# Hybrid gMLP, pooling and expert layer: another order of loads and first tiles in the prologue

## The diff under test

SyncE loads all eight modulation chunks and then the v weights, in four parts of 1 MB in place of two of 2 MB, with token tile 2 behind the first part. Tiles 0 and 1 are normalized and turned between the modulation products (behind the fifth and the seventh chunk), tile 0 into a spare part of bank 7. The high and low parts of the v weights, which were partly made between the modulation chunks, are now all made afterwards; the low parts of rows 3 and 6 on GpSimd. The products of tile 1 with the first four weight rows stand between the two halves of tile 0's, and the third turn stands before the rest of tile 1's. ScalarE copies the conditioning vector before, and issues its eight small loads behind the normalization of tile 1. The three counters `m0_made`, `m1_made` and `m2_made` become one, an unused one goes, and the output weights are loaded in four parts too; these edits are left out of the diff except for one.

```diff

+        XS_AT = 64
+
+        WV_DVE, WV_POOL = (0, 1, 2, 4, 5, 7), (3, 6)
+        WV_LOW = (w_lo_k, 1), (w_lo_k, 2), (w_lo_k, 3), (w_lo_pool, 1), (w_lo_k, 4), (w_lo_k, 5), (w_lo_pool, 2), (w_lo_k, 6)
+        NLOW = len(WV_DVE)
         R_G1, R_B2, R_A2, R_G2 = range(4)
...
             x_tile(1, 1, 0, False)
-
-            def wv_half(a):
-                k = a * KD // 2
-                sp.dma_start(wv_raw[:, k:k + KD // 2, :], w_in_k[:, k:k + KD // 2, AW:2 * AW]
-                             ).then_inc(w_in_rows[a], 16)
-
-            wv_half(0)
             for n in range(4, NADA_V):
                 ada_chunk(n, n % 4, adaV)
-            wv_half(1)
+
+            def wv_quarter(a):
+                k = a * KD // 4
+                sp.dma_start(wv_raw[:, k:k + KD // 4, :], w_in_k[:, k:k + KD // 4, AW:2 * AW]
+                             ).then_inc(w_in_rows[a], 16)
+
+            wv_quarter(0)
+            x_tile(2, 0, 1, False)
+            for a in range(1, 4):
+                wv_quarter(a)

             def step(q, par, half, looped):
-                if looped or q < NQ:
+                if looped or 2 < q < NQ:
                     x_tile(q, par, half, looped)
...
             sp.wait_ge(ada_mm, NADA_V + NADA_F)
-            for a in range(2):
-                k = a * KD // 2
-                sp.dma_start(wo_raw[:, k:k + KD // 2, :], w_out[0].rearrange("(k p) n -> p k n", p=P)[
-                    :, k:k + KD // 2, :]).then_inc(w_in_rows[a], 16)
+            for a in range(4):
+                k = a * KD // 4
+                sp.dma_start(wo_raw[:, k:k + KD // 4, :], w_out[0].rearrange("(k p) n -> p k n", p=P)[
+                    :, k:k + KD // 4, :]).then_inc(w_in_rows[a], 16)
             f_over(sp)
...

+            def wv_low_of(k):
+                wait_apart(pool, w_hi_k, k + 1, pool_passed)
+                pool.tensor_tensor(wv_lo[:, k, :], wv_raw[:, k, :], wv_hi[:, k, :].bitcast(F32),
+                                   ALU.subtract).then_inc(w_lo_pool, 1)
+
             x_root(0, 0, False)
-            run_steps(pool, step, 0, NQ + 2, 4, 8)
+            x_root(1, 1, False)
+            wv_low_of(WV_POOL[0])
+            keep_h(0, 0, False)
+            wv_low_of(WV_POOL[1])
+            x_root(2, 0, False)
+            keep_h(1, 1, False)
+            run_steps(pool, step, 2, NQ + 2, 4, 8)

...

-            def wv_high(first):
-                for k in range(first, first + KD // 2):
-                    act.wait_ge(w_in_rows[k // (KD // 2)], 16)
+            def wv_high(first, last):
+                for k in range(first, last):
+                    act.wait_ge(w_in_rows[k // (KD // 4)], 16)
                     act.activation(wv_hi[:, k, :], wv_raw[:, k, :], ACT.Copy).then_inc(w_hi_k, 1)

+            act.wait_ge(consts, 3)
+            act.wait_ge(pre_cp, 1)
+            act.activation(c_high[:, :, 0:NC], cT[:, :, :], ACT.Copy)
+            act.activation(c_split[:, :, 0:NC], cT[:, :, :], ACT.Copy).then_inc(c_hi_made, 1)
             x_norm(0, 0, 0, False)
-            wv_high(0)
-            act.wait_ge(consts, 3)
+            x_norm(1, 1, 0, False)
             act.dma_start(wr[:, :, 0:NGR], w_router_grp[0].rearrange("(p k) g -> p k g", k=KD)).then_inc(later_in, 16)
...
                 act.dma_start(w00[:, :], w_spatial[:, :, 0, 0].to_broadcast([NS, HD])).then_inc(later_in, 16)
-            act.wait_ge(pre_cp, 1)
-            act.activation(c_high[:, :, 0:NC], cT[:, :, :], ACT.Copy)
-            act.activation(c_split[:, :, 0:NC], cT[:, :, :], ACT.Copy).then_inc(c_hi_made, 1)

...

-            step(0, 0, 0, False)
-            wv_high(KD // 2)
-            run_steps(act, step, 1, NQ + 1, 4, 8)
+            wv_high(0, 2)
+            h_high(0, 0, False)
+            wv_high(2, 4)
+            h_high(1, 1, False)
+            wv_high(4, KD)
+            x_norm(2, 0, 1, False)
+            run_steps(act, step, 2, NQ + 1, 4, 8)
             high(0, 0, 0, 0)
...
                 row_chunk(n)
-                if n >= 3 and n < 7:
-                    wv_low(n - 3)
             dve.wait_ge(mod_tr, NADA_V)
...
                 sl = slice(0, NS) if sample else slice(PRM, PRM + 1)
-                ps = banks(0, 2)[:, 0:KD * cols].rearrange("p (k n) -> p k n", n=cols)
+                ps = (PS[:, 7, XS_AT:XS_AT + KD * NS] if sample else banks(0, 2)).rearrange("p (k n) -> p k n", n=cols)
                 wait(dve, xT_made, q + 1)
...

-            step(0, 0, 0, False)
-            for k in range(KD // 2, KD):
+            h_of(0, 0, False)
+            wv_low(0)
+            h_low(0, 0, False)
+            h_of(1, 1, False)
+            wv_low(1)
+            wv_low(2)
+            h_low(1, 1, False)
+            for k in WV_DVE[3:]:
                 wv_low(k)
             dve.wait_ge(later_in, LATER)
-            run_steps(dve, step, 1, NQ + 1, 4, 8)
+            run_steps(dve, step, 2, NQ + 1, 4, 8)

...
                                   bsb[:, bass.ds(q, 1), :].to_broadcast([P, NT, P]), ALU.add
-                                  ).then_inc(m0_made, 1)
-                dve.wait_ge(m0_made, q + 1)
+                                  ).then_inc(gated, 1)
+                dve.wait_ge(gated, q * 3 + 1)
                 dve.wait_ge(u_made, q + 1)
                 dve.scalar_tensor_tensor(m0[:, :], m0[:, :], 0.5, u[:, :], ALU.mult, ALU.mult
-                                         ).then_inc(m1_made, 1)
-
-                dve.wait_ge(m1_made, q + 1)
+                                         ).then_inc(gated, 1)
+
+                dve.wait_ge(gated, q * 3 + 2)
                 dve.wait_ge(ta_made, q + 1)
                 dve.scalar_tensor_tensor(m0[:, :], ta[:, :], 1.0, m0[:, :], ALU.add, ALU.mult
-                                         ).then_inc(m2_made, 1)
+                                         ).then_inc(gated, 1)
                 if looped or q + 1 < HD:
...
             def x_turn(q, looped):
-                rows = NS if not looped and q == 0 else P
+                sample = not looped and q == 0
+                rows = NS if sample else P
+
+                to = PS[:, 7, XS_AT:XS_AT + KD * NS] if sample else banks(0, 2)
                 wait(pe, x_normed, q + 1)
-                wait(pe, h_scaled, q)
+                if looped or q >= 2:
+                    wait(pe, h_scaled, q)
                 for k in range(KD):
-                    mm = pe.transpose(banks(0, 2)[:, k * rows:(k + 1) * rows], xn[0:rows, k * P:(k + 1) * P],
+                    mm = pe.transpose(to[:, k * rows:(k + 1) * rows], xn[0:rows, k * P:(k + 1) * P],
                                       ident[0:rows, 0:rows])
...

-                        pe.wait_ge(w_lo_k, k + 1)
+                        pe.wait_ge(*WV_LOW[k])
                     for j, (a, b) in enumerate(((ht_hi, wv_hi), (ht_hi, wv_lo), (ht_lo, wv_hi))):
...
                     turn_rows(n - 1)
+                if n == 4:
+                    x_turn(0, False)
+                if n == 6:
+                    x_turn(1, False)
             turn_rows(NADA_V - 1)
-            x_turn(0, False)

...
                 v_products(0, 0, False, half, range(KD // 2))
-            x_turn(1, False)
+            pe.wait_ge(ht_lo_made, 2)
+            for half in range(2):
+                v_products(1, 1, False, half, range(KD // 2))
             v_products(0, 0, False, 0, range(KD // 2, KD))
             v_products(0, 0, False, 1, range(KD // 2, KD)).then_inc(v_mm, 1)
-            run_steps(pe, step, 2, NQ + 1, 4, 8)
+            x_turn(2, False)
+            v_products(1, 1, False, 0, range(KD // 2, KD))
+            v_products(1, 1, False, 1, range(KD // 2, KD)).then_inc(v_mm, 1)
+            run_steps(pe, step, 3, NQ + 1, 4, 8)

```

More of the change, by code:

```diff
@@ L359, in trunk_step @@
         eid_made = sem("eid_made")
-        wts_made = sem("wts_made")
         route = sem("route")
@@ L423, in trunk_step @@
         hT_kept = sem("hT_kept")
-        w_in_rows = sems("w_in_rows", 2)
+        w_in_rows = sems("w_in_rows", 4)
         w_hi_k = sem("w_hi_k")
         w_lo_k = sem("w_lo_k")
+        w_lo_pool = sem("w_lo_pool")
         v_mm = sem("v_mm")
@@ L456, in trunk_step @@
         yb_mm = sem("yb_mm")
-        m0_made = sem("m0_made")
-        m1_made = sem("m1_made")
-        m2_made = sem("m2_made")
+        gated = sem("gated")
         yb1_made = sem("yb1_made")
@@ L1070, in f_step @@
                 act.wait_ge(blk_mm, q * 3 + (NG + 1))
-                wait(act, m1_made, q)
+                wait(act, gated, q * 3 - 1)
                 act.activation(in_thirds(u[:, :]), thirds(par), ACT.Gelu_apprx_tanh).then_inc(u_made, 1)
@@ L1078, in f_step @@
                 act.wait_ge(blk_mm, q * 3 + (NG + 2))
-                wait(act, m2_made, q)
+                wait(act, gated, q * 3)
                 act.wait_ge(spare_read, q + 1)
@@ L1143, in _ @@
                 for k in range(KD):
-                    act.wait_ge(w_in_rows[k // (KD // 2)], 32)
```

(10 more changed lines are left out.)

## What the kernel has to compute

```python
mod = einsum("bd,de->be", silu(c), w_ada) + b_ada            # 9 rows x 6144
sh1, sc1, gt1, sh2, sc2, gt2 = split(mod, 6)
h = rms_norm(x, g_pre_mix) * (1 + sc1) + sh1                 # 1032 tokens x 1024
z = einsum("btd,dk->btk", h, w_in)                           # u, v, p, ga, gb
v = layer_norm(gelu(v), ln_v_g, ln_v_b)
y_a = gelu(u) * chunk_mix(v, w_spatial, b_spatial)
merged = sigmoid(ga) * y_a + sigmoid(gb) * pool_mix(p)
x = x + gt1 * rms_norm(merged @ w_out, g_post_mix)
# then a hierarchical mixture of 32 experts, and a last residual
```

## Where the time went without the edit

| | |
|---|---|
| time, median of 3 (lowest to highest) | 988.62 us (988.6 to 989.27) |
| span of the profiled execution | 987.7 us |
| TensorE busy (matmuls) | 860.5 us, 87% |
| TensorE weight loads | 747.0 us, 76% |
| VectorE busy | 443.0 us, 45% |
| ScalarE busy | 267.7 us, 27% |
| GpSimd busy | 174.0 us, 18% |
| from HBM and to it | 147.97 MB and 34.42 MB |

### Profiler output for the unedited kernel

The page is one execution under the profiler, slowest core; times in us unless marked ns, Lnnn a source line. Parts: engine busy times, 40 slices in busy tenths (PEclk is TensorE's granted clock), DMA queues, the critical chain, the costliest instruction groups (busy, mean ns, idle before and its releaser), DMA issues. The chain is left out here.

```text
span 987.7 us, 14037 instructions
## 1 busy us (share of the span) xinstructions
PE 860.5 (87%) x5215; PEld 747.0 (76%) x5215; DVE 443.0 (45%) x740; ACT 267.7 (27%) x360; POOL 174.0 (18%) x264
## 2 busy tenths in 40 slices
PE   7889999999999999999998799895359999999500
PEld 3368889998999999999998487784358888888400
DVE  0367785564252442514423667787601111111175
ACT  2343322313133121322212324232012222222252
POOL 1023330000000000000000211212323333333132
PEclk9999999999999999999999899997569999999855
DMA  9901226506615154251522644423569899982184
GB/s 319 318 3 65 85 78 197 175 2 181 187 53 151 61 157 140 66 164 46 149 81 111 199 169 153 128 72 142 213 240 329 335 333 345 349 305 74 58 316 181
DMA packets 111743, 166.17 MB, mean 168 GB/s; under 512 B 12504, under 2 KB 84280, under 8 KB 110648
## 3 DMA queue, kind: packets, MB, share of 16 engines
q1 hardware_dynamic: 96471, 138.64, 42.1%
q0 software_dynamic: 11264, 21.58, 5.9%
q10 hardware_dynamic: 3960, 5.33, 1.7%
HBM read 147.97 MB, written 34.42 MB: 185 GB/s over the span
## 5 line engine op out<-in xcount | busy, mean ns | idle before, releaser
L1818 PE MATMUL PS<-hT_hi,w_hi 128*128 128x344 f32 x672 | 146.7, 326 | 0.0
L1818 PE MATMUL PS<-hT_lo,w_hi 128*128 128x344 f32 x672 | 142.7, 320 | 0.0
L1818 PE MATMUL PS<-hT_hi,w_lo 128*128 128x344 f32 x672 | 141.6, 319 | 0.0
L2012 PEld LDWEIGHTS PS<-hgT,wgu 128*128 128x128 f32 x1024 | 120.6, 194 | 16.6 <-issue 13.9
L2012 PE MATMUL PS<-hgT,wgu 128*128 128x128 f32 x1024 | 121.1, 277 | 1.6 <-DVE hgT L1673 1.6
L1818 PEld LDWEIGHTS PS<-hT_hi,w_hi 128*128 128x128 f32 x672 | 112.3, 188 | 3.4 <-issue 3.4
L1818 PEld LDWEIGHTS PS<-hT_lo,w_hi 128*128 128x128 f32 x672 | 113.6, 189 | 0.0
L1818 PEld LDWEIGHTS PS<-hT_hi,w_lo 128*128 128x128 f32 x672 | 111.9, 188 | 0.0
L1673 DVE COPY hgT<-PS 128x512 f32<-128x512 f32 x32 | 22.1, 692 | 169.8 <-PE PS L2005 169.8
L1347 DVE TENSOR_TENSOR w_lo<-wraw,w_hi 128x1024 fp32r<-128x1024 f32 x28 | 34.2, 1222 | 85.5 <-ACT w_hi L1032 85.4
L1941 PE MATMUL PS<-wo_hi,mt_hi 128*128 128x512 f32 (+1 forms) x144 | 59.7, 415 | 8.7 <-DVE mt_lo L1504 8.7
(11 more groups left out here) (221 smaller groups left out, 1287.4 us busy)
## 6 DMA issues: line engine op xcount, KB each, us to landing
ada_raw<-in_w_ada_dram SPq DMA_DIRECT2D x16, 1024.0 KB, 7.4
wgu<-in_w_exp_gate_dram SPq DMA_DIRECT2D x32, 512.0 KB, 5.0
wgu<-in_w_exp_up_dram SPq DMA_DIRECT2D x32, 512.0 KB, 10.1
wd<-in_w_exp_down_dram SPq DMA_DIRECT2D x32, 512.0 KB, 10.6
wraw<-in_w_in_dram SPq DMA_DIRECT2D x28, 512.0 KB, 7.9
adaV<-in_w_ada_dram SPq DMA_DIRECT2D x8, 1024.0 KB, 12.4
yg<-expert_outs SPq DMA_DIRECT2D x8, 1024.0 KB, 6.5
merged<-mg POOLq DMA_DIRECT2D x8, 516.0 KB, 3.0
```

Source lines behind the costliest of these rows:

```text
L1818: mm = pe.matmul(PS[:, REGION[region] + t, 0:THIRD], a[hslot][:, k, :], b[:, k, t * THIRD:(t + 1) * THIRD], start=(k == 0 and j == 0), sto ...
L2012: mm = pe.matmul(PS[:, bank, j * P:(j + 1) * P], wgu_[:, j, k, :], hgt[:, k, :], start=(k == 0), stop=(k == KD - 1))
```

## A guess before measuring

TensorE was taken to bound the kernel from 60 us on. Start 44.4 us plus 11.2, 11.0, third turn 1.0, idle 3.5 and slow clock 0.4 gives 71.5 against 72.5: minus 1.0, so 987.6 us, range 985.4 to 989.5.

## Timing with the edit

Slower: a run takes 1.0% more time than it did.

The changed kernel takes 998.88 us (median of 4, 998.11 to 1000.38) where the kernel before takes 988.94 us (median of 4 on the same chip): a ratio of 1.010, 95% interval 1.0084 to 1.0117. It is 1% slower.

The account below looks back on a forecast made before the run.

Parts of the forecast that it names:

- the first one: From 60 us on TensorE is busy without a gap, so only an earlier end of tile 1's v products counts.
- The wait of 3.16 us before the third turn: TensorE's wait before turning tile 2, claimed removed with the slow restart behind it (eight transposes 1.87 us against 1.04).
- The removed wait for the fifth modulation chunk: In the modulation, TensorE's 1.97 us wait for a chunk queued behind 2 MB of v weights should go.
- The start of the v products: After the modulation products end at 40.7 us, tile 0 is split and its v products start at 44.4 us.
- the way to a slower kernel: ScalarE's eight small loads behind tile 1's normalization delay weight rows; TensorE starves 3 us more, 990.6 us; slower: chance 0.09.
- The second weight row: During tile 0's v products, this row is ready at 48.05 us; TensorE idles 3 us, 0.5 us more behind it.
- The slow clock: After the idle gap in tile 0's products: about 1.2 us, 0.8 us where rows are missing anyway, 0.4 us charged.
- the gain of 1.0 us: Over the first two tiles' v products: end at 71.5 us where the kernel before has 72.5.

Follow-up runs that it names:

- the three causes undone together: Changed kernel with tile 0's v products before tile 1's, small loads ahead of tile 1's normalization, all low parts on VectorE: 990.29 us, 1.0014 of the kernel before.

## Afterwards

### Why the prediction was wrong

**The step that failed is the first one: that TensorE is busy without a gap from 60 us on, so that the change is worth only when tile 1's v products end.** TensorE was busy only because the other engines had a head start. Before, tile 3 was normalized 4.6 us ahead of its turn, tile 8 only 0.2 us ahead, since the other engines close a loop (SyncE stores a finished v and only then loads the next x tile, ScalarE and GpSimd normalize it, and GpSimd's root for the next v stands behind that) which takes 12.4 to 12.9 us a tile against TensorE's 11.78. The change puts half of tile 1's products between the halves of tile 0's, so tile 0's v is stored 8.9 us later (81.7 in place of 72.8 us) and tile 2 is turned at 68.8 in place of 59.2 us, with only 24 products (5.5 us) to follow it. The way from this turn to the next, over scaling and rounding of tile 2 and the normalization of tile 3, took 8.15 us: 1.64 us of wait at the fourth turn (tile 3), and no slack behind it, for 3.6 us more over five tiles. This is the main cause: with tile 0's products put back ahead of tile 1's, and the third turn between them, the kernel took 993.7 us in place of 998.9, against 989.35 for the kernel before. That the later waits are the loop is shown too: with the x load taken from behind the v store they vanished, and the time was 996.1 us.

**The wait of 3.16 us before the third turn (that of tile 2) was booked as won.** It did go, and the slow restart with it (the eight transposes took 1.04 us in place of 1.87). But the turn came 9.6 us later, behind both tiles' first halves and tile 0's second, so the wait was traded for a turn too late for the loop.

**The removed wait for the fifth modulation chunk** was right: the 1.97 us are gone and the modulation products ended near 40.8 us, as forecast (40.7). It bought 0.85 us, since the turns of tiles 0 and 1 stand among these products now (the last transposes of modulation rows start at 40.80 in place of 41.65 us).

**The start of the v products, forecast at 44.4 us, came at 45.5.** ScalarE's program, which issues eight small loads behind tile 1's normalization, was held 7.27 us by one of them, and reached the first weight row at 43.03 us. The prediction named this as the way to a slower kernel, at 3 us; with the small loads put ahead of that normalization the kernel took 997.3 us, so it is worth about 1.6 us. It was not the main cause.

**The second weight row, forecast at 48.05 us, came at 51.4.** Of these 3.4 us, 1.1 are the late start, and 2.2 are a cost that the sum did not have: VectorE and GpSimd did not make low parts side by side. In the changed kernel's view of the v weights' tiles (min, median, max ns of one):

```profile
L1282 DVE TENSOR_TENSOR wv_lo<-wv_raw,wv_hi x6: 1211/1238/3395, 44.1 to 58.1; 128x1024 fp32r<-128x1024 f32 x6
```

The one of 3395 ns began at 47.99 us, while GpSimd was at its own from 47.26 to 50.28 us, and ended 1.1 us after it, which is what it takes alone. VectorE stood still until GpSimd was through. In the Trainium skill, the page "SBUF — State Buffer", section "Who interferes with whom", has it that a VectorE instruction with two inputs in SBUF contends with a GpSimd one that reads SBUF, and that whoever issues first has the shared ports for its whole instruction while the other blocks. The trace agrees (3.40 us against 1.21). With GpSimd's two rows given to VectorE the kernel took 996.6 us, 2.3 us less, and the second row came 3.7 us behind tile 0's first products in place of 5.9.

**The slow clock was under-sized.** After 4.45 us without a matmul the matmuls of tile 0 come 0.43 us apart in place of 0.23. The granted clock from 45.5 to 55 us is 0.50, the lower level, 1.2 GHz. From 51.42 us on it costs 1.7 us (21 matmuls in 6.49 us, against 4.83 at 0.23), where 0.4 us had been charged.

Together: the products of the first two tiles ended at 75.3 us, not at the forecast 71.5; the gain of 1.0 us was a loss of 2.65 us, and 5.2 us, the wait of 1.64 us at the fourth turn and the 3.6 us behind it, came from where the prediction had looked for nothing. With the three causes undone together the kernel took 990.3 us and its next stage started at 154.31 us, where it had started before the change (154.24). So what is left of the change gains nothing that was measured: TensorE waits 2.0 us less for the fifth chunk and 3.2 us less for the third turn, but 6.1 us for split tokens and weight rows, where it had waited 1.4 us for them before. The kernel was still 1.7 us above the 988.57 us of the kernel before taken beside it (interval from 1.0 to 1.0028), which stays open.

### What to carry to other kernels

An engine that is busy without a gap in a loop may be living on a head start. For each tile compare when its input is ready with when it is used: if that margin shrinks from tile to tile, the other engines' loop is the slower one, and whatever is moved ahead of the loop pays for every us of margin that it takes. When the halves of two tiles are interleaved to bridge a wait for weights, count how much work stays between the later feeding steps, not only what fills the wait. And before work is given to GpSimd to help VectorE, look in the trace how long each takes while the other runs: here three subtractions on VectorE with one on GpSimd beside them took 5.66 us, and five on VectorE alone 5.76 us.

### What the runs showed of the hardware

- A load of 2 KB spread over all partitions held ScalarE's program 3.90 us at its issue in the kernel before, 7.27 us in the changed kernel and 3.22 us where the small loads stand ahead of tile 1's normalization. All loads together moved 348 GB/s from 20 to 30 us in the kernel before and 397 GB/s from 30 to 40 us in the changed one. The arithmetic behind the eight small loads in the same program waits as well: 11.40 us of ScalarE's idle time in the changed kernel.
- GpSimd's subtraction of 128x1024 took 2.35 to 3.36 us where VectorE's takes 1.21, and its small operations are held too: a copy of 128x64 took 1.22 us in place of 0.23, and an operation on 128x1 took 1.05 us in place of 0.19, both while VectorE was making low parts; with all low parts on VectorE it took 3.02 us.
- TensorE's clock fell after 4.45 us without a matmul, and it did not fall after 1.43 us without one in the kernel before, where the matmuls behind it came 0.23 us apart. After 2.65 us without one it fell in one kernel and not in another: with the small loads put ahead of tile 1's normalization the next window, 44.0 to 45.5 us, shows 0.50, and with all three edits 44.4 to 45.0 us shows 1.00.
